# Regrouping the first transfers of an eight-core decoder-layer kernel

## The chip, the cores and the metric

The kernel runs on the 8 cores of one Trainium2 chip. The metric is the device time of the slowest core, in microseconds (us), as a median over runs. Every core has its own 16 DMA engines; cores 0 and 1, 2 and 3, 4 and 5, 6 and 7 are neighbours, and "even" and "odd" cores below are the first and the second of such a pair.

## The reference, cut to what matters

One layer of a decoder on x of 512 rows by 1024 columns, float32:

```
h = rms_norm(x, attn_norm)                       # 1024 gains
proj = h @ w_in                                  # q, k, v of three mixers, a low-rank gate, three merge gates
y_a = sliding_window_attention(rope(norm(qa)), rope(norm(ka)), va, sinks)
y_b = moba_attention(rope(norm(qb)), rope(norm(kb)), vb)
y_c = rms_norm(gla(qg, kg, vg, log_sigmoid(a_low @ w_alpha + b_alpha) / 16), g) * silu(r)
x = x + (sum of sigmoid(gate_i) * (y_i @ w_branch_i)) @ w_out
x = x + (silu(h2 @ w_gate) * (h2 @ w_up)) @ w_down      # h2 = rms_norm(x, ffn_norm)
```

The rotary tables need `positions`; both attentions mask the keys that a row must not see.

## The kernel before, in words

**Who does what.** Each core computes the 64 output rows that are its own. It is given 512 rows of x, transposed (its own 64 last, the rows before them ahead, padded with zeros where there are none), and computes keys and values for all 512, queries and gates for its 64. No core waits for another.

**The weights are one stream.** `PANELS` lists the panels of weights in the order of their use: kga, kb, q, gate0, kva, rqg, vg, gate1, gate2, br0, vb, br2, br1, out, then the feed-forward panels fg, fu and down. They are cut into 78 chunks of up to 1 MB, and SP's queue (L383) loads them in that order into a ring of 11 slots of 1 MB; nine further slots open later in memory that other tiles have left. A chunk is issued when the TensorE step that frees its slot is done (`pe_steps`, L378). So SP runs ahead of TensorE by the size of the ring, and what lands when is set by the stream until the ring is full, and by TensorE from there.

**Two kinds of panel.** A `kv_panel` (kga, kb, kva, vg, vb; L934) multiplies all 512 rows in split precision: for each of the 8 steps k over the 1024 columns of x, ScalarE rounds the weights to `whi` (L468) and VectorE forms the rest `ring_lo` (L645); TensorE then makes three products per block of 128 rows: rounded x by rounded weights, rest of x by rounded weights, rounded x by the weights' rest. A `pair_panel` (L980, L981) multiplies the core's 64 rows straight from the ring, its two halves side by side.

**The start.** x's k-th tile `xT[:, k, :]` (128 partitions by 512) comes in by `load_xT(k)` on SP's queue (L371), between the first chunks, after the table `XT_AFTER`. ScalarE's queue issues three small loads: `gcol`, the norm's gains (8 numbers per partition), `posi`, the positions (5 per partition), and `kmask`, one row of 512 numbers that is read once for each of the 128 partitions. ScalarE waits for `gcol`, then for each k for x's tile, scales and rounds it to `hT_h` (L477) and rounds the weights; VectorE forms the rest `hT_l` (L713) and `ring_lo`. TensorE runs 8 products of ones by ones (`WARM_UP`, L1002), then the panel kga, then kb. GpSimd builds constants, then waits for `kmask` and turns it into the masks `mask_m` and `mask_w`.

**After kb** come the panels q and gate0. In their time the gate of the linear attention is prepared: VectorE takes `la` from PSUM (L751) behind its share of kva's first four steps, which wait for the landing of the chunk kva; ScalarE does Exp and Ln, VectorE finishes `la` and only then forms `ring_lo` of kva's last four steps, for which TensorE waits. After that TensorE goes through rqg, vg, gate1, the scores and gate2 (L1162 is a small product of the window attention between two parts of gate2) to the end.

Of the kernel before, what the change touches and what calls it, by code (L numbers as in the profile page):

```python
# [124 lines left out]
XT_AFTER = {0: (1, 2), 1: (3, 4), 2: (5, 6), 3: (7,)}  # L125

WARM_UP = 8
# [8 lines left out]
Q_FG, Q_GQ, Q_GKB, Q_GKA, Q_SINK, Q_GLAG, NQ = 0, 8, 72, 136, 200, 204, 205  # L136


def build_layer(nc, x_T, x_own, pos, attn_gain, small_in, w_alpha, key_bias, weights, out):
    ctx = ExitStack()  # L140
    with ctx:
# [14 lines left out]
        def at(name, shape, dt, offset):  # L156
            return nc.alloc_sbuf_tensor_at(name, shape, dt, offset=offset)
# [25 lines left out]
        kmask = at("kmask", [P, S], F32, R_LA)  # L183
        la = at("la", [P, T + 2, GK], F32, R_LA)
# [6 lines left out]
        xT = at("xT", [P, K, S], F32, R_KB)  # L191
# [57 lines left out]
        wal = small("wal", [P, GK])  # L249

        sr = at("sr", [P, 2 * GDV], F32, R_LOW)
        ycT = at("ycT", [P, GH, OWN], F32, R_LOW + 1024)
# [8 lines left out]
        gcol = small("gcol", [P, K])  # L261
        posi = small("posi", [P, T + 1], I32)
        posf = small("posf", [P, T + 1])
        sm = small("sm", [P, NQ])
# [31 lines left out]
        xT_landed = [sem(f"xT_landed{n}") for n in range(K)]  # L296
        gain_landed, pos_landed, small_landed = sem("gain_landed"), sem("pos_landed"), sem("small_landed")
        r_ready, r2_ready = sem("r_ready"), sem("r2_ready")
        bias_landed, own_landed = sem("bias_landed"), sem("own_landed")
# [68 lines left out]
        @block.sync  # L368
        def _(sp_):
            def load_xT(k):  # L370
                sp_.dma_start(xT[:, k, :], x_T[k, :, :]).then_inc(xT_landed[k], 16)  # L371

            load_xT(0)
            for i, (first, cols) in enumerate(CHUNKS):
                s, use, dep = PLACE[i]
                if dep != AT_ONCE:

                    sp_.wait_ge(pe_steps, CHUNK_STEP[dep])  # L378
                if dep == AT["vb", 0][0] and PLACE[i - 1][2] != dep:
# [12 lines left out]
            for n in range(2):  # L392
                sp_.wait_ge(out_landed[n], 16)

        @block.gpsimd
        def _(pool):
# [14 lines left out]
            link(G.memset(ident[:, :], 0.0))  # L411
            keep(ident[:, :], ALU.not_equal, 0, -1, 1, 1.0).then_inc(consts, 1)
# [24 lines left out]
            pool.wait_ge(bias_landed, 16)  # L437
# [9 lines left out]
        def _(act):  # L447
# [155 lines left out]
        def _(dve):  # L603
# [47 lines left out]
            def angles():  # L651

                dve.wait_ge(pos_landed, 16)
                dve.wait_ge(freqs, 1)
                link(V.tensor_copy(posf[:, :], posi[:, :]))
# [22 lines left out]
            def tables():  # L678

                dve.wait_ge(small_landed, 32)  # L680
# [29 lines left out]
            dve.wait_ge(gain_landed, 16)  # L710
# [5 lines left out]
            V.tensor_tensor(hO[:, :, :], xT[:, :, PAST:S], gcol[:, :].unsqueeze(2).to_broadcast([P, K, OWN]),  # L716
# [199 lines left out]
        def _(pe):  # L916
# [110 lines left out]
            pe.wait_ge(small_landed, 32)  # L1027
# [317 lines left out]
def build_program():  # L1345
    nc = bass.Bass("TRN2", target_bir_lowering=False)

    def arg(name, shape, dt=F32, kind="ExternalInput"):
        return nc.dram_tensor(name, shape, dt, kind=kind).ap()

    build_layer(nc, arg("in_x_T", [K, P, S]), arg("in_x_own", [P, 512]),
                arg("in_pos", [P, T + 1], I32), arg("in_attn_gain", [P, K]), arg("in_small", [P, NQ]),
                arg("in_w_alpha", [P, GK]),
                arg("in_key_bias", [1, S]), arg("in_weights", [STREAM]), arg("out", [P, 512], kind="ExternalOutput"))
    return nc
# [42 lines left out]
```

## Time and profile before

| | us |
|---|---|
| median of 3 runs (251.89 to 252.67) | 252.57 |
| the profiled execution, its own time | 252.29 |
| its span, the slowest core (core 4) | 250.7 |
| spans of the eight cores | 244.1 to 250.7 |
| TensorE busy, share of the span | 91% |
| moved from HBM on that core | 76.33 MB |

The profile is of one execution; its rows are of the slowest core where no other is named. Times in it run from the first instruction of that core, so 1.59 us of the execution's own time lie outside the span. TensorE's "busy" is modelled and includes waits inside a product. "PEclk" is the clock that was granted, as a share of 2.4 GHz. The DMA share is the busy share of the 16 DMA engines.

### The profile page before, as it was taken

What the parts mean: (1) busy time and instruction counts of PE and PEld (TensorE: products, weight loads), DVE (VectorE), ACT (ScalarE), POOL (GpSimd) and SP (SyncE); (2) the same over time, 40 slices, a digit from 0 to 9 for tenths busy, and PEclk for the clock granted to TensorE, in tenths of its full rate; (3) what the DMA queues carried; (4) which work ended last, traced back from release to release, by engine and by line L of the source; (5) the groups of instructions that cost most, each with busy time, mean ns of one, the idle gap of its engine ahead of it and who ended that gap; (6) DMA issues with size and microseconds to landing.
All of it is one profiled execution on the core that took longest, in us unless ns stands there. A gap on an engine that the chain in (4) does not pass through costs nothing.

```text
span 250.7 us, 3882 instructions; the slowest of 8 cores (244.1 to 250.7 us)
## 1 busy us (share of the span) xinstructions
PE 229.4 (91%) x1316; PEld 137.2 (55%) x1317; DVE 101.5 (41%) x273; ACT 69.4 (28%) x135; POOL 9.4 (4%) x34
## 2 busy tenths in 40 slices
PE   5799979999999999999999999999999999766564
PEld 5699868633958887354438887755333334212120
DVE  1377797548899971175452220232031211000001
ACT  2387440617864233294212214001010100000000
POOL 6430000000000000000000000000000000000000
PEclk9999999999999999999999999999999999999999
DMA  5999999999999999794999999999999999999951
GB/s 110 169 320 328 348 323 342 333 332 328 316 337 341 342 322 331 241 298 191 308 295 333 324 346 333 333 337 337 350 339 345 339 331 335 315 345 341 332 243 44
DMA packets 13555, 76.84 MB, mean 307 GB/s; under 512 B 1760, under 2 KB 2272, under 8 KB 6112
## 3 DMA queue, kind: packets, MB, share of 16 engines
q1 hardware_dynamic: 13104, 76.33, 91.7%
q10 hardware_dynamic: 432, 0.27, 1.3%
q8 instruction: 11, 0.18, 0.3%
q14 instruction: 8, 0.07, 0.1%
HBM read 76.33 MB, written 0.26 MB: 306 GB/s over the span
## 4 chain that ended last, share of the span: by engine, by line
PE 53%; DMA 26%; SPq 13%; ACT 2%; DVE 2%; issue 2%; DVEq 0%; ACTq 0%
PE PS L934 28%; DMA ring<-in_weights 23%; SPq L383 13%; PE PS L980 12%; PE PS L991 3%; DMA xT<-in_x_T 3%; PE PS L1134 2%; PE PS L1214 1%; PE PS L1109 1%; PE PS L1042 1%; PE PS L1057 1%; PE PS L1183 1%; PE PS L992 1%; PE PS L981 1%; PE PS L1224 1%
## 5 line engine op out<-in xcount | busy, mean ns | idle before, releaser
L980 PE MATMUL PS<-ring,hO 128*64 128x512 f32 (+1 forms) x176 | 73.1, 567 | 0.0
L981 PE MATMUL PS<-ring,hO 128*64 128x512 f32 (+1 forms) x176 | 73.1, 567 | 0.0
L980 PEld LDWEIGHTS PS<-ring,hO 128*64 128x64 f32 x176 | 23.1, 137 | 40.7 <-issue 40.5
L934 PE MATMUL PS<-whi,hT_h 128*128 128x512 f32 (+2 forms) x144 | 39.9, 374 | 3.0 <-ACT whi L468 2.8
L934 PE MATMUL PS<-ring_lo,hT_h 128*128 128x512 f32 (+2 forms) x144 | 38.1, 360 | 1.7 <-DVE ring_lo L645 1.7
L934 PE MATMUL PS<-whi,hT_l 128*128 128x512 f32 (+2 forms) x144 | 38.4, 363 | 0.0
L934 PEld LDWEIGHTS PS<-whi,hT_h 128*128 128x128 f32 x144 | 25.4, 196 | 8.3 <-issue 5.3
L980 PE MATMUL PS<-ring,aT 128*64 128x512 f32 x44 | 20.9, 598 | 9.8 <-DMA ring<-in_weights 9.7
L468 ACT ACTIVATE whi<-ring 128x512 fp32r<-128x512 f32 (+2 forms) x40 | 20.6, 543 | 32.8 <-PE PS L934 20.6
L934 PEld LDWEIGHTS PS<-ring_lo,hT_h 128*128 128x128 f32 x144 | 25.8, 192 | 6.0 <-issue 2.3
L934 PEld LDWEIGHTS PS<-whi,hT_l 128*128 128x128 f32 x144 | 26.2, 196 | 3.8
L645 DVE TENSOR_TENSOR ring_lo<-ring,whi 128x512 fp32r<-128x512 f32 (+2 forms) x40 | 22.3, 591 | 14.9 <-ACT whi L468 14.2
L981 PEld LDWEIGHTS PS<-ring,hO 128*64 128x64 f32 x176 | 23.1, 137 | 0.0
L981 PE MATMUL PS<-ring,aT 128*64 128x512 f32 x44 | 21.2, 605 | 0.0
L980 PEld LDWEIGHTS PS<-ring,aT 128*64 128x64 f32 x44 | 5.1, 136 | 24.0 <-issue 24.0
L908 DVE COPY aT<-PS 128x256 f32<-128x256 f32 (+1 forms) x6 | 2.1, 397 | 24.9 <-PE PS L1224 24.9
L600 ACT ACTIVATE th<-PS,rr 128x512 f32<-128x512 f32 (+1 forms) x3 | 2.0, 653 | 31.6 <-PE PS L981 22.3
L713 DVE SCALAR_TENSOR_TENSOR hT_l<-xT,gcol,hT_h 128x512 fp32r<-128x512 f32 x8 | 6.1, 765 | 9.8 <-ACT hT_h L477 9.7
L913 DVE TENSOR_TENSOR x_ab<-x_ab,PS 128x256 f32<-128x256 f32 x2 | 0.8, 418 | 18.6 <-PE PS L981 18.6
L992 PE MATMUL PS<-ring,mT 128*64 128x256 f32 x32 | 7.5, 382 | 0.0
L991 PE MATMUL PS<-ring,mT 128*64 128x256 f32 x32 | 7.5, 382 | 0.0
L477 ACT ACTIVATE hT_h<-xT,gcol 128x512 fp32r<-128x512 f32 x8 | 5.8, 719 | 5.3 <-DMA xT<-in_x_T 5.2
(263 smaller groups left out, 238.6 us busy)
## 6 DMA issues: line engine op xcount, KB each, us to landing
ring<-in_weights SPq DMA_DIRECT2D x58, 1024.0 KB, 21.2
ring<-in_weights SPq DMA_DIRECT2D x12, 768.0 KB, 26.0
xT<-in_x_T SPq DMA_DIRECT2D x8, 256.0 KB, 8.4
ring<-in_weights SPq DMA_DIRECT2D x4, 512.0 KB, 10.5
ring<-in_weights SPq DMA_DIRECT2D x4, 272.0 KB, 8.3
kmask<-in_key_bias ACTq DMA_DIRECT2D x1, 256.0 KB, 9.1
x_ab<-in_x_own SPq DMA_DIRECT2D x1, 256.0 KB, 14.3
out<-x_ab SPq DMA_DIRECT2D x2, 128.0 KB, 1.8
```

What stands on the lines that cost most here:

```text
L383: sp_.dma_start(ring[s][:, 0:cols], src).then_inc(w_landed[s], 16)
L468: A(whi[n % HI_RING][:, 0:w], slot_of(name, k, 0, w), ACT.Copy).then_inc(hi_done, 1)
L477: A(hT_h[:, k, :], xT[:, k, :], ACT.Copy, scale=gcol[:, k:k + 1]).then_inc(hT_hi, 1)
L645: V.tensor_tensor(lo_of(name, k, w), slot_of(name, k, 0, w), whi[n % HI_RING][:, 0:w].bitcast(F32), ALU.subtract).then_inc(lo_done, 1)
L713: V.scalar_tensor_tensor(hT_l[:, k, :], xT[:, k, :], gcol[:, k:k + 1], hT_h[:, k, :].bitcast(F32), ALU.mult, ALU.subtract).then_inc(hT_lo, 1)
L934: return mm(PS[:, KV_BANK[name][j], c0:c0 + w], (hT_l if part == 1 else hT_h)[:, k, rows], weights_, start=k == 0 and part == 0 and not (s ...
L980: mm(PS[0:OWN, BANK[name], 0:a], lhs, slot_of(name, k, 0, a), start=k == 0, stop=k == kt - 1)
L981: mm(PS[OWN:P, BANK[name], 0:a], lhs, slot_of(name, k, a, w), start=k == 0, stop=k == kt - 1).then_inc(pe_steps, 1)
L991: mm(PS[0:OWN, bank, 0:256], lhs, slot_of(name, k, 256 * n, 256 * n + 256), start=k == 0, stop=k == kt - 1)
L992: last = mm(PS[OWN:P, bank, 0:256], lhs, slot_of(name, k, 512 + 256 * n, 768 + 256 * n), start=k == 0, stop=k == kt - 1)
L1042: mm(PS[:, 2 + t // 2, (t % 2) * GK:(t % 2 + 1) * GK], m[:, :], rows, start=n == 0, stop=n == len(parts) - 1)
L1134: last = mm(PS[r, 4, (h // 2) * GDV:(h // 2 + 1) * GDV], ex[rows, t, h * GDK:(h + 1) * GDK], vg[rows, t, h * GDV:(h + 1) * GDV], start=t = ...
```

## The change

- The norm's gains (8 columns), the positions (5) and one number (the count of keys that don't exist for this core, written three times) are put in front of x's first tile on the host: one transfer of 528 columns, `x_head`. The three loads on ScalarE's queue are gone.
- x comes in four pieces: the head with tile 0, tiles 1 and 2, tiles 3 and 4, tiles 5 to 7. Each piece is laid out so that a partition's share is contiguous. A tile may be used when its whole piece has landed.
- The key mask is made on the chip: GpSimd writes the column numbers with an iota and compares them with the count.
- ScalarE begins with an operation on the constant ones, which waits for nothing that is loaded.
- The two small loads `sm` and `wal` become one, `smalls`, issued one chunk earlier.
- Ten warm-up products take the place of eight. The tile `ycT` gets memory of its own.

```diff
-XT_AFTER = {0: (1, 2), 1: (3, 4), 2: (5, 6), 3: (7,)}
-WARM_UP = 8
+HEAD = 16
+X_PIECES = [(0, 1), (1, 3), (3, 5), (5, 8)]
+X_PIECE = {k: n for n, (a, b) in enumerate(X_PIECES) for k in range(a, b)}
+WARM_UP = 10
...
-            def load_xT(k):
-                sp_.dma_start(xT[:, k, :], x_T[k, :, :]).then_inc(xT_landed[k], 16)
+            def load_xT(n):
+                k0, k1 = X_PIECES[n]
+                if n == 0:
+                    sp_.dma_start(x_all[:, 0:HEAD + S], x_head).then_inc(xT_landed[n], 16)
+                else:
+                    src = bass.AP(x_T.tensor, (k0 - 1) * P * S, [[(k1 - k0) * S, P], [1, (k1 - k0) * S]])
+                    sp_.dma_start(xT[:, k0:k1, :].rearrange("p k s -> p (k s)"), src).then_inc(xT_landed[n], 16)
...
-                for k in XT_AFTER.get(i, ()):
-                    load_xT(k)
-                if i == 5:
-                    sp_.dma_start(sm[:, :], small_in).then_inc(small_landed, 16)
-                    sp_.dma_start(wal[:, :], w_alpha).then_inc(small_landed, 16)
+                if i + 1 < len(X_PIECES):
+                    load_xT(i + 1)
+                if i == 4:
+                    sp_.dma_start(smalls[:, :], small_in).then_inc(small_landed, 16)
...
             link(G.memset(ident[:, :], 0.0))
+            G.iota(column[:, :], pattern=[[1, S]], base=0, channel_multiplier=0, allow_small_or_imprecise_dtypes=True)
...
-            pool.wait_ge(bias_landed, 16)
+            pool.wait_ge(xT_landed[0], 16)
+            link(G.tensor_scalar(kmask[:, :], column[:, :], unseen, NEG, ALU.is_lt, ALU.mult))
...
-            act.dma_start(gcol[:, :], attn_gain).then_inc(gain_landed, 16)
-            act.dma_start(posi[:, :], pos).then_inc(pos_landed, 16)
-            act.dma_start(kmask[:, :], key_bias.to_broadcast([P, S])).then_inc(bias_landed, 16)
...
-            act.wait_ge(gain_landed, 16)
+            act.wait_ge(ones_set, 1)
+            A(rr[:, 7:8], ones[:, 0:1], ACT.Copy)
             for k in range(K):
-                act.wait_ge(xT_landed[k], 16)
+                act.wait_ge(xT_landed[X_PIECE[k]], 16)
```

SP's queue at the start of the program, before (`ring_43` and so on are slots of the ring, 544 columns are a chunk of kga):

```order
L371 DMA xT<-in_x_T 128x512
L383 DMA ring_43<-in_weights 128x544
L371 DMA xT<-in_x_T 128x512 x2
L383 DMA ring_44<-in_weights 128x544
L371 DMA xT<-in_x_T 128x512 x2
L383 DMA ring_45<-in_weights 128x544
L371 DMA xT<-in_x_T 128x512 x2
L383 DMA ring_46<-in_weights 128x544
L371 DMA xT<-in_x_T 128x512
L383 DMA ring_47<-in_weights 128x1024
L383 DMA ring_48<-in_weights 128x1024
L387 DMA sm<-in_small 128x205
```

And with the change:

```order
L376 DMA x_all<-in_x_head 128x528
L391 DMA ring_43<-in_weights 128x544
L379 DMA x_all<-in_x_T 128x1024
L391 DMA ring_44<-in_weights 128x544
L379 DMA x_all<-in_x_T 128x1024
L391 DMA ring_45<-in_weights 128x544
L379 DMA x_all<-in_x_T 128x1536
L391 DMA ring_46<-in_weights 128x544
L391 DMA ring_47<-in_weights 128x1024
L395 DMA smalls<-in_small 128x464
```

Seven loads of x tiles behind the first have become three, at the same places between the chunks, and the small load stands ahead of the second chunk of kb.

ScalarE at the start of the program, before:

```order
L456 DMA gcol<-in_attn_gain 128x8
L457 DMA posi<-in_pos 128x5
L458 DMA kmask<-in_key_bias 128x512
L477 ACTIVATE hT_h<-xT,gcol 128x512
L468 ACTIVATE whi_85<-ring_43 128x272
```

And with the change:

```order
L480 ACTIVATE rr<-ones 128x1
L483 ACTIVATE hT_h<-x_all 128x512
L473 ACTIVATE whi_85<-ring_43 128x272
```

The three loads are gone from ScalarE's queue, and a one-column operation stands ahead of the first rounding of x.

## Rows read from the trace of the kernel before

**Rows 1.** Spans and granted clock of the eight cores.
```profile
core 0: 249.4 us, clock 0.999
core 1: 246.0 us, clock 0.993
...
core 4: 250.7 us, clock 1.000
core 5: 244.1 us, clock 0.999
core 6: 248.5 us, clock 0.999
core 7: 246.0 us, clock 0.986
```

**Rows 2.** Core 4 in stretches: PE, PEld, DVE, ACT, POOL, clock, DMA share, GB/s.
```profile
15.00:95.00 80.00, 78.30 (x435) 57.51 (x434) 62.87 (x146) 39.27 (x70) 0.70 (x1) 1.00 1.00 332
99.50:102.50 3.00, 3.00 (x16) 1.19 (x14) 0.00 (x0) 2.12 (x4) 0.00 (x0) 1.00 0.49 164
116.00:118.50 2.50, 2.50 (x22) 1.05 (x19) 0.84 (x4) 0.59 (x1) 0.00 (x0) 1.00 0.00 0
120.00:240.00 120.00, 109.86 (x661) 55.26 (x657) 23.40 (x62) 12.01 (x24) 0.00 (x0) 1.00 1.00 334
```

**Rows 3.** Core 5, the same view of one stretch.
```profile
116.00:118.50 2.50, 2.50 (x17) 1.19 (x17) 1.79 (x4) 0.69 (x2) 0.00 (x0) 1.00 0.96 393
```

**Rows 4.** Core 4, DMA queues from 2 to 15 us: packets, MB, share.
```profile
q1 hardware_dynamic: 1238, 2.32, 69.2%
q10 hardware_dynamic: 432, 0.27, 24.5%
```

**Rows 5.** Core 5, the same view and stretch.
```profile
q1 hardware_dynamic: 1726, 3.26, 90.0%
q10 hardware_dynamic: 432, 0.27, 7.5%
```

**Rows 6.** Core 4, ScalarE's timeline at the start: start, length, instruction, idle before.
```profile
4.69 1.28 ACT L477 ACT_TABLE_LOAD   x1 [4.69 <-DMA gcol<-in_attn_gain]
5.99 0.72 ACT L477 ACTIVATE hT_h<-xT,gcol 128x512 fp32r<-128x512 f32 x1
7.01 0.43 ACT L468 ACTIVATE whi<-ring 128x272 fp32r<-128x272 f32 x1 [0.30 <-DMA ring<-in_weights]
```

**Rows 7.** Core 4, the loads of x: shortest, median, longest to landing.
```profile
DMA to landing us min/median/max: 3.3/8.4/10.8
```

**Rows 8.** Core 4, TensorE's timeline: warm-up, first products, a wait at 37 us.
```profile
1.47 3.75 PE L1002 MATMUL PS<-ones 128*128 128x128 f32 x16 [1.47 <-DVE ones L633]
8.74 1.11 PE L934 MATMUL PS<-whi,hT_l 128*128 128x272 f32 x4
14.37 0.67 PE L934 MATMUL PS<-whi,hT_l 128*128 128x272 f32 x4
37.20 1.16 PE L934 MATMUL PS<-ring_lo,hT_h 128*128 128x512 f32 x4 [1.38 <-DVE ring_lo L645]
```

**Rows 9.** Core 4, timelines around kva: ScalarE, TensorE, and L1162.
```profile
55.62 1.34 ACT L468 ACTIVATE whi<-ring 128x256 fp32r<-128x256 f32 x4 [5.08 <-DMA ring<-in_weights]
66.40 0.47 PE L934 MATMUL PS<-ring_lo,hT_h 128*128 128x256 f32 x2 [0.32 <-DVE ring_lo L645]
122.61 1.15 PE L1162 MATMUL PS<-pwT,kva 128*64 128x64 f32 x32
```

**Rows 10.** Core 5, the same three places.
```profile
53.12 1.33 ACT L468 ACTIVATE whi<-ring 128x256 fp32r<-128x256 f32 x4 [5.40 <-DMA ring<-in_weights]
63.91 0.47 PE L934 MATMUL PS<-ring_lo,hT_h 128*128 128x256 f32 x2 [0.63 <-DVE ring_lo L645]
120.11 1.15 PE L1162 MATMUL PS<-pwT,kva 128*64 128x64 f32 x32
```

**Rows 11.** Core 4, GpSimd's first mask operation.
```profile
11.31 0.50 POOL L408 TENSOR_SCALAR_AFFINE_SELECT kmask<-kmask 64x64 f32<-64x64 f32 x1 [2.67 <-DMA kmask<-in_key_bias]
```

More of the change, by code:

```diff
@@ L135, with build_layer @@
 SS_Q = T * HEADS
-Q_FG, Q_GQ, Q_GKB, Q_GKA, Q_SINK, Q_GLAG, NQ = 0, 8, 72, 136, 200, 204, 205
-def build_layer(nc, x_T, x_own, pos, attn_gain, small_in, w_alpha, key_bias, weights, out):
+Q_FG, Q_GQ, Q_GKB, Q_GKA, Q_SINK, Q_GLAG, NS = 0, 8, 72, 136, 200, 204, 208
+def build_layer(nc, x_head, x_T, x_own, small_in, weights, out):
     ctx = ExitStack()
@@ L189, in build_layer @@
         invf = at("invf", [P, HD // 2], F32, R_LA + 4096 + 2560)
-        xT = at("xT", [P, K, S], F32, R_KB)
+        x_all = at("x_all", [P, HEAD + K * S], F32, R_KB - HEAD * 4)
+        xT = x_all[:, HEAD:].rearrange("p (k s) -> p k s", k=K)
+        gcol, posi, unseen = x_all[:, 0:K], x_all[:, K:K + T + 1].bitcast(I32), x_all[:, K + T + 1:K + T + 2]
         kb = at("kb", [P, T, HEADS, HD], F32, R_KB)
@@ L260, in build_layer @@
         stq = small("stq", [P, HD])
-        gcol = small("gcol", [P, K])
-        posi = small("posi", [P, T + 1], I32)
         posf = small("posf", [P, T + 1])
-        sm = small("sm", [P, NQ])
+        smalls = small("smalls", [P, NS + GK])
+        sm, wal = smalls[:, 0:NS], smalls[:, NS:NS + GK]
         mask_m = small("mask_m", [P, S], BF16)
@@ L295, in build_layer @@
         w_landed = [sem(f"w_landed{s}") for s in range(ALL_SLOTS)]
-        xT_landed = [sem(f"xT_landed{n}") for n in range(K)]
-        gain_landed, pos_landed, small_landed = sem("gain_landed"), sem("pos_landed"), sem("small_landed")
+        xT_landed = [sem(f"xT_landed{n}") for n in range(len(X_PIECES))]
+        small_landed = sem("small_landed")
         r_ready, r2_ready = sem("r_ready"), sem("r2_ready")
-        bias_landed, own_landed = sem("bias_landed"), sem("own_landed")
+        own_landed = sem("own_landed")
         out_landed = [sem(f"out_landed{n}") for n in range(2)]
@@ L1026, in _ @@
             pe.wait_ge(low_out, 1)
[L1027 removed]
+            pe.wait_ge(small_landed, 16)
             pe.wait_ge(kb_out, T)
@@ L1349, in arg @@
         return nc.dram_tensor(name, shape, dt, kind=kind).ap()
[L1351 to L1354, printed above, removed]
+    build_layer(nc, arg("in_x_head", [P, HEAD + S]), arg("in_x_T", [(K - 1) * P * S]), arg("in_x_own", [P, 512]),
+                arg("in_small", [P, NS + GK]), arg("in_weights", [STREAM]), arg("out", [P, 512], kind="ExternalOutput"))
     return nc
@@ L1372 @@
         a(ffn_norm).reshape(K, P).T, np.concatenate([rows(swa_q_norm, OWN), rows(moba_q_norm, OWN)], 0),
-        rows(moba_k_norm, P), rows(swa_k_norm, P), sinks, a(gla_out_norm).reshape(P, 1)], 1)
+        rows(moba_k_norm, P), rows(swa_k_norm, P), sinks, a(gla_out_norm).reshape(P, 1),
+        np.zeros((P, 3), np.float32)], 1)
     w_alpha = np.zeros((T, 32, GK), np.float32)
@@ L1385 @@
         pos = np.concatenate([pos_padded[seen].reshape(T, P), np.tile(positions[own], 2).reshape(1, P)], 0)
-        bias = np.zeros((1, S), np.float32)
-        bias[0, 0:PAST - c * OWN] = NEG
+        x_T = x_padded[seen].T.reshape(K, P, S)
+        head = np.concatenate([a(attn_norm).reshape(K, P).T, a(pos.T).astype(np.int32).view(np.float32),
+                               np.full((P, HEAD - K - T - 1), PAST - c * OWN, np.float32), x_T[0]], 1)
+        pieces = [x_T[k0:k1].transpose(1, 0, 2).reshape(-1) for k0, k1 in X_PIECES[1:]]
         maps.append({
-            "in_x_T": a(x_padded[seen].T.reshape(K, P, S)),
+            "in_x_head": a(head), "in_x_T": np.concatenate(pieces),
             "in_x_own": a(x[own].reshape(OWN, 2, 512).transpose(1, 0, 2).reshape(P, 512)),
-            "in_pos": a(pos.T), "in_attn_gain": a(a(attn_norm).reshape(K, P).T), "in_small": packed,
-            "in_w_alpha": w_alpha, "in_key_bias": bias, "in_weights": weights})
+            "in_small": np.concatenate([packed, w_alpha], 1), "in_weights": weights})
     res = run_bass_kernel_spmd(build_program(), maps, core_ids=list(range(NCORES)))
```

13 lines of the change are left out of this document (6 added, 7 removed).

## The prediction, made before the changed kernel had run

> **What bounds the kernel now.** I read the spans of the cores first, because the metric is the slowest of eight. They fall into two groups: the even cores take 248.5 to 250.7 us, the odd ones 244.1 to 246.0 [rows 1]. The means of the four pairs run from 247.7 us (cores 0 and 1) to 247.25 us (cores 6 and 7), with 247.4 us for cores 4 and 5: almost one number. So the slowest core stands 3.3 us above a level, 247.4 us, that every pair shares, and the question is what splits the pairs.
>
> Second, busy time by stretches. On core 4 the DMA engines are full from 15 to 95 us at 332 GB/s and from 120 to 240 us at 334 GB/s. Between them they run out of work twice: share 0.49 from 99.5 to 102.5 us, 0.00 from 116 to 118.5 us [rows 2]. There SP has issued all that fits, and the next chunk waits for TensorE. The end is thus set in two steps: TensorE's progress up to about 120 us says when the stream may go on, and what is left of the stream takes the rest at a fixed rate. TensorE in turn waits near 66 us for the rests of kva's weights [rows 9, 10]. That wait ends a chain of ScalarE and VectorE work that begins with the landing of the chunk kva: 55.62 to 66.40 us on core 4 is 10.78 us, 53.12 to 63.91 on core 5 is 10.79 us. The landing is a matter of bytes moved since the start. So a microsecond saved in the stream's first 15 us should pass through the landing of kva, the chain, TensorE up to L1162, the end of the second dip, and the last chunk.
>
> Third, the queues at the start. From 2 to 15 us core 4 moved 2.32 MB on SP's queue and core 5 moved 3.26 MB. The three loads of ScalarE's queue, the same 432 packets and 0.27 MB on both, held 24.5% of core 4's DMA engines and 7.5% of core 5's [rows 4, 5], that is 3.2 and 1.0 us of all sixteen. The 0.94 MB that core 4 lacks are 2.8 us at 332 GB/s, and kva's weights are used 2.50 us later there, L1162 begins 2.50 us later [rows 9, 10]. The broadcast of `kmask` is nearly all of that queue's bytes. It is therefore my cause of the split, and the change removes it.
>
> **The change, part by part.**
>
> *ScalarE's three loads go.* A lower bound of the gain: SP's queue gets the freed share at the bytes per share that it had. Core 4: 2.32 x 93.7 / 69.2 = 3.14 MB, 0.82 MB more, 2.5 us at 332 GB/s. Core 5: 3.26 x 97.5 / 90.0 = 3.53 MB, 0.27 MB more, 0.8 us. The mean of the pair is 1.65 us. An upper bound: the rate of later, 332 GB/s, from 2.6 us on, gives 4.1 MB, so 5.4 us for core 4 and 2.5 us for core 5, a mean of 3.95 us. I take 3.75 MB, a little over half way from the mean lower value, 3.34 MB, to the upper: core 4 gains 1.43 MB or 4.3 us, core 5 0.49 MB or 1.5 us, a mean of 2.9 us.
>
> *The head and ScalarE's first operation.* Before, ScalarE waits to 4.69 us for the gains, loads its table in 1.28 us, and rounds x at 5.99 us [rows 6]. The first tile of x took 3.3 us at best to land, from an issue at 1.06 us, so it lay there at about 4.4 us [rows 7]. Now the table is loaded under that wait, and `hT_h` can start at 4.4 us. Its 0.26 MB are 0.8 us at 332 GB/s, so I reckon a landing as 3.6 us plus the bytes up to it at that rate. The weights' first chunk, ready at 7.01 us on core 4 [rows 6], should then land at 3.6 + 0.54/0.332 = 5.2 us. First product near 6 us instead of 7.7: about 1.5 us for TensorE at the start.
>
> *Warm-up.* Sixteen instructions take 3.75 us [rows 8], 0.234 us each, so ten products end near 1.47 + 20 x 0.234 = 6.15 us, just when the first real product could start. Cost at most 0.2 us, and the gap of 2.5 us is closed. The level of the clock is read from a group of four products: 1.11 us at first, 0.67 us by 14 us [rows 8]. The granted clock in the stretches' rows says 1.00, the level of 2.4 GHz; the long groups look like the level of 1.2 GHz. The two first steps are six such groups, at 0.44 us each 2.6 us of TensorE's time, which a start at the fast pace would save. I count none of it in the sum: TensorE's lead only lengthens its wait for kva's rests.
>
> *x in four pieces.* The bytes ahead of each chunk are the same, but tile 5 now waits for tiles 6 and 7: 0.5 MB or 1.6 us later in the order. Tiles 1 and 2 land at about 3.6 + 1.07/0.332 = 6.8 us. A step is three groups of 0.67 us that overlap, I take 1.5 us, so the first step's products end at 7.7 us or later. Tiles 5 to 7 land at about 3.6 + 2.94/0.332 = 12.5 us; TensorE asks for step 5 at 6.15 + 5 x 1.5 = 13.7 us or later. Nothing waits, with 1 us of cover; without the cover a wait of up to 1.6 us falls on TensorE alone. Four SP issues fewer save queue time that is spent ahead of a full stream: nothing.
>
> *The wait of 1.38 us at 37 us* [rows 8] is for VectorE, whose angles and sums of squares begin after kb's first weights. Those come earlier with the stream, by 4.3 us on core 4 against 1.5 us for TensorE's first product, so the wait should go. That too only adds lead.
>
> *GpSimd.* The iota (512 columns) and the comparison (512 columns) are two operations that the trace doesn't show. The nearest row, a select on 64 columns, takes 0.50 us [rows 11]; eight times that for each is 4 us, the upper bound, against nothing as the lower. I take 1 us each, nearer to the row. GpSimd waited 2.67 us for `kmask` up to 11.31 us, and is free of it now. The masks are asked for by VectorE at `la`, after 55 us: hidden with 40 us of cover. The load `smalls` has the same bytes as its two halves.
>
> *The sum.* Core 5 is the measure of an undisturbed start: kva's weights at 53.1 - 1.5 = 51.6 us; the chain of 10.79 us; TensorE goes on at 62.4 us, at L1162 at 118.6 us. It has to be there in time: on core 5 it waited 0.63 us, so it asked at 63.3 us, and 1.5 us sooner is 61.8 us, still ahead of 62.4. The even cores reach the same time, 4.0 us sooner than core 4 now. From L1162 to the end of the span core 4 took 128.1 us and core 5 124.0 us, a mean of 126.05 us: 118.6 + 126.05 = 244.7 us for both. One cost comes on top. While core 4 stood still, core 5 moved 393 GB/s instead of about 332 [rows 2, 3]; a stall of one serves the other. When both stall together that is lost: 61 GB/s x 2.5 us = 0.15 MB, 0.5 us. 245.2 us is then the level of a pair. The slowest of eight stands above it: within the even cores of rows 1 the slowest is 1.2 us over their mean of 249.5. I take 0.7 us, since the start is a source of that spread as well. Span 245.9 us, 4.8 us under 250.7. The profiled execution's own time was 252.29 us and the median is 252.57, 0.28 us more, so the change is taken from the median: 252.57 - 4.8 = 247.8 us.
>
> **A rule weighed.** The row: one core of a pair alone at 393 GB/s, both together 332 GB/s each [rows 2, 3]. The Trainium skill, HBM Reference, section "Specifications (TRN2)", says that a lone core reaches about 425 GB/s while two of a pair have about 358 each. By that rule the lost help would be 67 GB/s x 2.5 us, an estimate of 0.5 us like the row's. It speaks against the change: a pair in step has no idle partner to profit from. No sum above goes by it.
>
> **The rivals.**
>
> - *The even cores stay behind in part.* Then only the lower bound is gained: 2.5 us on core 4, 0.8 us on core 5. The pair's level is 247.4 - 1.65 + 0.3 = 246.0 us, and 2.8 - 1.7 = 1.1 us of difference at the start, against 2.8 us before, leaves two fifths of the 3.3 us, 1.3, and 0.5 us of spread: 247.8 us, a time of 249.7. For it: per share of the engines core 4 moved 3.35 MB and core 5 3.62 MB, so even cores were slower on SP's queue too. Against it: that may be the same disturbance.
> - *Nothing changes.* The slow start of the even cores has another cause, and the broadcast is slow because of it and not the reverse; the queue's 1.0 us on core 5 is won back by a larger lead and a longer stall. 252.5 us. Against it: bytes and share of the two queues add up too well.
> - *Slower.* The pairs come into step while the start gains nothing: then each core loses its partner's stalls, 61 GB/s over 2.5 us and over half of 3 us, 0.24 MB or 0.75 us, and the time is 253.3 us. It decides where the start gains less than 0.75 us. By the figures of the Trainium skill, HBM Reference, it would be an estimate of 0.8 us. Against it: a start without gain would also leave the even cores where they are, out of step.
>
> **How the numbers follow.** Forecast 0.64 with its own range 245.5 to 248.8 (the upper bound of the gain, 1.05 us more in the pair's mean and half a microsecond less spread, and 1 us of further spread); even cores behind 0.22; nothing changes 0.07; slower 0.07. A measurement tells about 0.3% or 0.75 us. Faster by more: 0.86; within it 0.07; slower 0.07. The range reaches from the forecast's low end through most of the second case: 245.5 to 250.3.
>
> **What would show it.** From 2 to 15 us there is one queue, with about 3.75 MB on all cores; ScalarE's first rounding of x starts near 4.4 us; the first product follows the warm-up at about 6.2 us without a gap; no wait at 37 us; kva's weights are rounded near 51.6 us, with a wait of TensorE for the rests behind it of more than 0.63 us; L1162 near 118.6 us on every core; even and odd spans within 1.5 us; the second dip in the stream at the same time in both cores of a pair. It would be wrong if even cores still move less than 3 MB in that stretch, if the chain behind kva is longer than 10.8 us, or if after L1162 more than 126.6 us are left.

## The result and the profile after

On one chip the changed kernel took 249.71 us and the kernel before 252.24 us, medians of ten runs each: a ratio of 0.9906 with a 95% interval of 0.9883 to 0.9928. That is 2.5 us faster by the medians and 0.94% by the ratio. The forecast was 247.8 us, 4.8 us faster: the direction came, and about half of the size. On another chip, where the kernel before takes only 248.7 us, the same kernel gave 0.9952 [0.9929, 0.9974] (the run `after_again` below), half of that again. Some executions fall into a slower state, such as three of these ten, in which two neighbouring cores ran at a lower clock and the time was 15 to 21 us longer: the two medians above include them, the ratios and everything below do not.

The profiled execution took 249.62 us. First the spans of the cores, which answer to [rows 1]:

```profile
core 0: 246.4 us, clock 1.000
core 1: 246.6 us, clock 1.000
...
core 4: 244.3 us, clock 1.000
core 5: 248.1 us, clock 0.993
core 6: 247.4 us, clock 0.986
core 7: 246.7 us, clock 0.993
```

The even cores are no longer behind the odd ones. The mean of all eight is 246.4 us, where it was 247.4 us, and the slowest stands 1.7 us over it, where it stood 3.3 us. The 2.6 us between the two spans are 1.0 us of level and 1.6 us of spread. Pairs still differ (cores 4 and 5 by 3.8 us here).

The DMA queues from 2 to 15 us, core 4 and then core 5, packets, MB and share of 16 engines, answer to [rows 4, 5]:

```profile
q1 hardware_dynamic: 1177, 3.34, 91.9%
```

```profile
q1 hardware_dynamic: 1193, 3.42, 93.8%
```

The second queue is gone, and core 4 moves a megabyte more than it did. All eight cores lie between 3.34 and 3.54 MB.

ScalarE on core 5 at the start (start, length, instruction, idle before, and what ended it):

```profile
1.41 1.28 ACT L480 ACT_TABLE_LOAD   x1 [1.41 <-DVE ones L639]
2.71 0.20 ACT L480 ACTIVATE rr<-ones 128x1 f32<-128x1 f32 x1
4.27 0.72 ACT L483 ACTIVATE hT_h<-x_all 128x512 fp32r<-128x512 f32 x1 [1.36 <-DMA x_all<-in_x_head]
4.89 0.41 ACT L473 ACTIVATE whi<-ring 128x272 fp32r<-128x272 f32 x1
9.08 0.72 ACT L483 ACTIVATE hT_h<-x_all 128x512 fp32r<-128x512 f32 x1 [3.77 <-DMA x_all<-in_x_T]
```

The table is loaded while nothing has landed yet, and the first rounding begins at 4.27 us, where core 4 began at 5.99 us [rows 6]. Then ScalarE stands still for 3.77 us, because tile 1 may be used only when the whole piece of tiles 1 and 2 is there. TensorE on the same core:

```profile
1.48 3.89 PE L1007 MATMUL PS<-ones 128*128 128x128 f32 x20 [1.48 <-DVE ones L639]
5.56 0.74 PE L939 MATMUL PS<-whi,hT_h 128*128 128x272 f32 x4 [0.19 <-ACT whi L473]
...
10.37 0.74 PE L939 MATMUL PS<-whi,hT_h 128*128 128x272 f32 x4 [3.05 <-ACT whi L473]
...
11.56 1.11 PE L939 MATMUL PS<-ring_lo,hT_h 128*128 128x272 f32 x4
12.47 1.11 PE L939 MATMUL PS<-whi,hT_h 128*128 128x272 f32 x4
```

(the first line is the warm-up, ten products of two instructions each), and the stretch behind its gap, with the granted clock as the third number from the right:

```profile
10.40:14.30 3.90, 3.90 (x21) 3.90 (x22) 3.57 (x8) 2.63 (x6) 2.67 (x6) 0.61 0.97 318
```

The gap in front of the first product has closed (2.47 us on core 4 before). A new one of 3.05 us has opened one step later, and behind it the groups of four products fall back from 0.67 to 1.11 us: the granted clock of the stretch is 0.61, mostly the level of 1.2 GHz. On all eight cores this gap is 1.0 to 3.1 us long and the next step begins at 9.7 to 10.4 us. Cores 5, 6 and 7 (gaps of 3.05, 2.33 and 2.93 us) fall back to the slow pace until 13 to 15 us; core 4, with 1.02 us, does not:

```profile
9.69 0.74 PE L939 MATMUL PS<-whi,hT_h 128*128 128x272 f32 x4 [1.02 <-ACT whi L473]
...
11.26 0.66 PE L939 MATMUL PS<-whi,hT_h 128*128 128x272 f32 x4
```

Of the clock the Trainium skill, TensorE: Matmul & The Clock Gate, section "What's actually happening", says that the throttled state is the default and activity lifts it. The rows of core 5 agree: the pace that it had by 6 us was lost again in a gap. But the length of the gap alone does not decide it. Core 3 stood for 2.39 us, longer than core 6, and its next groups take 0.66 to 0.68 us:

```profile
10.06 0.74 PE L939 MATMUL PS<-whi,hT_h 128*128 128x272 f32 x4 [2.39 <-ACT whi L473]
10.64 0.66 PE L939 MATMUL PS<-whi,hT_l 128*128 128x272 f32 x4
```

The places around kva, which answer to [rows 9, 10]: ScalarE's rounding on core 5, and L1162 of before, now L1167, on core 5; then TensorE's wait for the rests and L1167 on core 4.

```profile
52.15 1.33 ACT L473 ACTIVATE whi<-ring 128x256 fp32r<-128x256 f32 x4 [3.66 <-DMA ring<-in_weights]
120.05 1.15 PE L1167 MATMUL PS<-pwT,kva 128*64 128x64 f32 x32
```

```profile
62.59 0.47 PE L939 MATMUL PS<-ring_lo,hT_h 128*128 128x256 f32 x2 [0.16 <-DVE ring_lo L651]
118.82 1.15 PE L1167 MATMUL PS<-pwT,kva 128*64 128x64 f32 x32
```

kva's weights are rounded between 51.5 and 52.5 us on all cores. But the wait of TensorE behind them is 0.16 us on core 4, 0.32 and 0.34 us on cores 1 and 2, and nothing on the other five. Where there is no wait, TensorE itself comes as late as the rests or later. How much later is read from the distance between the rounding of kva's weights and L1167: it is 67.0 to 67.1 us on cores 0 to 4, but 67.9, 68.4 and 67.5 us on cores 5, 6 and 7, the three with the slow groups. In the profile before it was 67.0 us on six cores, 68.0 us on core 2 and 67.7 us on core 7. Every core that shows the wait has 67.0 us. So that is the length of the chain, and what is above it is TensorE's own lateness. Core 5 reaches L1167 at 120.05 us, where it stood at 120.11 us before: this core has gained nothing there.

The stream's second dip, core 4 and then core 5; the last three numbers are clock, DMA share and GB/s:

```profile
114.50:116.00 1.50, 1.50 (x12) 1.01 (x13) 0.79 (x2) 0.90 (x2) 0.00 (x0) 1.00 0.93 393
116.00:117.50 1.50, 1.50 (x8) 0.43 (x6) 1.50 (x4) 0.00 (x0) 0.00 (x0) 1.00 0.97 399
```

```profile
114.50:116.00 1.50, 1.50 (x16) 0.78 (x13) 0.28 (x1) 0.67 (x1) 0.00 (x0) 1.00 0.00 0
116.00:117.50 1.50, 1.50 (x12) 0.76 (x12) 0.79 (x3) 0.62 (x2) 0.00 (x0) 1.00 0.68 235
120.00:238.00 118.00, 107.20 (x649) 54.40 (x646) 21.00 (x58) 12.00 (x24) 0.00 (x0) 1.00 1.00 333
```

The cores of this pair do not dip together: core 4 runs at 393 GB/s while core 5 stands still, as in [rows 2, 3] with the roles exchanged. Cores 0 and 1 do: from 112 to 115 us the DMA share of both lies between 0.52 and 0.79, and neither stands still. Afterwards the rate is what it was.

GpSimd's two new operations (core 5):

```profile
1.41 0.56 POOL L419 IOTA column<- 128x512 f32 x1
...
8.66 1.99 POOL L446 TENSOR_SCALAR kmask<-column,x_all 128x512 f32<-128x512 f32 x1 [0.24 <-POOL cmask L441]
```

2.55 us in all, and nobody waits for them.

### The profile page after: what moved, and what is told of

Read it like the earlier page. It is cut to its first block, busy times and chain, and to the rows that moved or that the text cites. A ratio compares the mean times of both kernels' runs of the same rounds, so it can differ in the third digit from the quotient of the medians.

```text
span 248.1 us, 3886 instructions; the slowest of 8 cores (244.3 to 248.1 us)
## 1 busy us (share of the span) xinstructions
PE 228.3 (92%) x1321; PEld 136.9 (55%) x1321; DVE 101.4 (41%) x273; ACT 69.1 (28%) x136; POOL 11.1 (4%) x36
## 4 chain that ended last, share of the span: by engine, by line
PE 69%; DMA 16%; SPq 12%; issue 1%; DVE 1%; ACT 0%; DVEq 0%; ACTq 0%
PE PS L939 34%; PE PS L985 20%; DMA ring<-in_weights 16%; SPq L391 12%; PE PS L996 3%; PE PS L1139 2%; PE PS L1219 1%; PE PS L1114 1%; PE PS L986 1%; PE PS L1047 1%; PE PS L1188 1%; PE PS L1062 1%; PE PS L997 1%; PE PS L1229 1%; PE PS L1117 0%
## 5 line engine op out<-in xcount | busy, mean ns | idle before, releaser
L939 PE MATMUL PS<-whi,hT_h 128*128 128x512 f32 (+2 forms) x144 | 39.3, 369 | 3.2 <-ACT whi L473 3.2
L985 PEld LDWEIGHTS PS<-ring,aT 128*64 128x64 f32 x44 | 5.1, 136 | 24.5 <-issue 24.5
L718 DVE SCALAR_TENSOR_TENSOR hT_l<-x_all,hT_h 128x512 fp32r<-128x512 f32 x8 | 6.1, 767 | 8.1 <-ACT hT_h L483 8.1
L483 ACT ACTIVATE hT_h<-x_all 128x512 fp32r<-128x512 f32 x8 | 5.7, 715 | 7.2 <-DMA x_all<-in_x_T 5.9
```

The source lines that it names most:

```text
L718: V.scalar_tensor_tensor(hT_l[:, k, :], xT[:, k, :], gcol[:, k:k + 1], hT_h[:, k, :].bitcast(F32), ALU.mult, ALU.subtract).then_inc(hT_lo, 1)
L939: return mm(PS[:, KV_BANK[name][j], c0:c0 + w], (hT_l if part == 1 else hT_h)[:, k, rows], weights_, start=k == 0 and part == 0 and not (s ...
L985: mm(PS[0:OWN, BANK[name], 0:a], lhs, slot_of(name, k, 0, a), start=k == 0, stop=k == kt - 1)
```

## The experiments

Each was timed in five rounds against the kernel before on the same chip. The chip of the result above is A, the experiments ran on two others, B and C. "Mean" is the mean span of the eight cores, "slowest" the largest, "pair" the mean absolute difference within a pair, each averaged over the executions that the ratio counts. "kva" is the start of the rounding of kva's weights and "L1162" the start of that product, both averaged over the eight cores of one profiled execution (the line number shifts with each kernel); L1162 less kva is 67.0 us where TensorE is nowhere late.

| kernel, chip | ratio [95%] | mean | slowest | pair | kva | L1162 |
|---|---|---|---|---|---|---|
| before, B and C | 1 | 244.6 to 244.7 | 247.2 to 247.7 | 4.0 to 4.2 | | |
| mask_on_chip, B | 0.9892 [0.9863, 0.9920] | 243.5 | 245.3 | 2.1 | 51.7 | 119.2 |
| broadcast_back, B | 1.0032 [1.0013, 1.0052] | 246.2 | 248.8 | 3.6 | 52.7 | 121.2 |
| eight_tiles, B | 0.9902 [0.9868, 0.9936] | 243.4 | 245.4 | 2.1 | 51.3 | 118.4 |
| warm8, B | 0.9947 [0.9922, 0.9972] | 244.2 | 246.3 | 2.3 | 50.9 | 118.8 |
| after_again, C | 0.9952 [0.9929, 0.9974] | 244.1 | 246.1 | 2.3 | 51.1 | 119.0 |
| tile1_alone, C | 0.9953 [0.9932, 0.9974] | 243.8 | 246.0 | 2.1 | 51.6 | 118.7 |
| warm18, C | 0.9923 [0.9894, 0.9952] | 243.9 | 245.3 | 1.3 | 51.3 | 118.6 |
| extra_load, C | 1.0041 [1.0020, 1.0061] | 246.5 | 248.1 | 1.8 | 52.0 | 121.1 |
| mask_full_rows, C | 0.9987 [0.9965, 1.0010] | 244.9 | 247.0 | 1.9 | 53.1 | 120.3 |
| eight_warm18, C | 0.9893 [0.9862, 0.9923] | 243.3 | 244.8 | 1.7 | 51.6 | 118.7 |
| eight_warm14, C | 0.9909 [0.9880, 0.9938] | 243.4 | 245.2 | 2.1 | 51.1 | 118.4 |
| mask_warm18, C | 0.9909 [0.9882, 0.9935] | 243.7 | 245.1 | 1.6 | 51.7 | 119.0 |

L1162 orders the large differences: the three experiments at 120.3 us or later are the slowest three. Differences of under 1 us in it do not show in the times: `mask_on_chip` with 119.2 us is as fast as `eight_tiles` with 118.4 us. It is read from one execution of each.

### The mask alone, and everything but the mask

`mask_on_chip` is the kernel before with the iota and the comparison; the count of missing keys rides with the gains, and eight tiles, three places of x's loads and eight warm-up products stay.

```diff
+            G.iota(column[:, :], pattern=[[1, S]], base=0, channel_multiplier=0, allow_small_or_imprecise_dtypes=True)
...
-            pool.wait_ge(bias_landed, 16)
+            pool.wait_ge(gain_landed, 16)
+            link(G.tensor_scalar(kmask[:, :], column[:, :], unseen, NEG, ALU.is_lt, ALU.mult))
...
-            act.dma_start(kmask[:, :], key_bias.to_broadcast([P, S])).then_inc(bias_landed, 16)
```

> The kernel before with one part of the change: the mask row is no longer read 128 times from HBM, GpSimd builds it from a count that rides with the gains (9 columns instead of 8). Everything else, eight tiles of x and the small loads on ScalarE's queue, as before. Theory (the broadcast splits the pairs): the even cores' bytes on SP's queue from 2 to 15 us rise from 2.3-2.45 MB to over 3.2 MB, even and odd no longer differ, the slowest span falls to about 248 us and the time to 249.7 us, all of the change's gain. Rival (the regrouping of x and the small loads carry it): the even cores stay under 2.8 MB, the time is within 0.3% of before.

`broadcast_back` is the changed kernel with the mask loaded again by the broadcast, on ScalarE's queue.

```diff
-            link(G.tensor_scalar(kmask[:, :], column[:, :], unseen, NEG, ALU.is_lt, ALU.mult))
+            pool.wait_ge(bias_landed, 16)
...
+            act.dma_start(kmask[:, :], key_bias.to_broadcast([P, S])).then_inc(bias_landed, 16)
```

> The changed kernel with the broadcast of the mask row back on ScalarE's queue, and no iota and comparison on GpSimd; the rest as changed. Theory: the even cores fall back to 2.5 MB or less on SP's queue from 2 to 15 us, and the time goes back to 252 us or more, since the second piece of x (0.5 MB) waits behind a halved stream. Rival (regrouping carries the gain): even cores stay over 3 MB, the time stays under 250.5 us.

The mask alone gives 0.9892, at least all that the change gives. Everything but the mask gives 1.0032: slower than before, as expected. The queues of core 0 and of core 1 in `broadcast_back`, 2 to 15 us:

```profile
q1 hardware_dynamic: 1163, 3.31, 82.5%
q10 hardware_dynamic: 144, 0.26, 8.4%
```

```profile
q1 hardware_dynamic: 994, 2.82, 77.8%
q10 hardware_dynamic: 144, 0.26, 15.7%
```

The split of the pairs is back, and this time cores 1, 2, 5 and 6 are the ones that suffer, with 2.7 to 2.8 MB on SP's queue where I had expected 2.5 MB or less, and on the even cores. On core 1 x's first tile is late by 4 us:

```profile
8.32 0.72 ACT L482 ACTIVATE hT_h<-x_all 128x512 fp32r<-128x512 f32 x1 [5.26 <-DMA x_all<-in_x_head]
```

So "even" and "odd" was an accident of the profile that I had: on chip B the kernel before has its slow core now first, now second in a pair, from execution to execution, and the signed differences average out to under 1 us where the absolute one is 4.2 us.

### The pieces of x

`eight_tiles` is the changed kernel with x in eight loads, placed as before.

```diff
-X_PIECES = [(0, 1), (1, 3), (3, 5), (5, 8)]
+X_PIECES = [(k, k + 1) for k in range(K)]
+XT_AFTER = {0: (1, 2), 1: (3, 4), 2: (5, 6), 3: (7,)}
...
-                if i + 1 < len(X_PIECES):
-                    load_xT(i + 1)
+                for n in XT_AFTER.get(i, ()):
+                    load_xT(n)
```

> The changed kernel with x in eight tiles again, in the order of before; the head, the mask, the small load and ten warm-up products as changed. If the grouping of x helps the stream (fewer and longer rows at the start): bytes from 2 to 15 us fall by 0.1 MB or more and the time is 0.5 us longer. Rival, that it costs TensorE a wait for tile 1 until the piece of tiles 1 and 2 has landed (8.8 to 9.1 us): tile 1 is rounded up to 1 us sooner, the time is 0 to 0.5 us shorter. No effect at all would say that TensorE's start is covered.

It gives 0.9902, and on the same chip `warm8`, which has the four pieces, 0.9947: the intervals overlap by a little, so this pair alone does not settle it. The stream did not lose by it: 3.22 to 3.62 MB from 2 to 15 us. What the trace shows is TensorE's start. TensorE on core 5:

```profile
8.77 0.74 PE L940 MATMUL PS<-whi,hT_h 128*128 128x272 f32 x4 [0.60 <-ACT whi L474]
...
63.28 0.48 PE L940 MATMUL PS<-ring_lo,hT_h 128*128 128x256 f32 x2 [1.37 <-DVE ring_lo L652]
```

Step 1 begins at 8.77 us instead of 10.37 us, there is no slow group behind it on any core, and TensorE arrives early enough at kva to wait 1.37 us for the rests. Core 5 is the one whose kva lands last; the other seven show no wait, but on all eight L1162 follows kva's rounding by 67.0 to 67.3 us, where `warm8` has 67.3 to 68.9 us. So TensorE's lateness is gone. That this makes the whole difference in time is not shown: L1162 is 0.4 us sooner than in `warm8`, the time 1.0 us shorter.

`tile1_alone` gives tile 1 a piece of its own and leaves the rest in pairs:

```diff
-X_PIECES = [(0, 1), (1, 3), (3, 5), (5, 8)]
+X_PIECES = [(0, 1), (1, 2), (2, 4), (4, 6), (6, 8)]
```

> The changed kernel with x in five pieces, tile 1 alone and then 2-3, 4-5, 6-7, so that step 1 no longer waits for tile 2. If TensorE's gap after the first step (it ends near 8 us, step 1 starts at 9.7 to 10.4 us) sets its later place: the gap shrinks by 0.8 us or more, L1162 comes about 0.8 us sooner, the time is 0.3 to 0.8 us shorter than the changed kernel's. Rival (the landing of kva's chunk and the chain behind it bind, since TensorE already waits there for up to 0.34 us): no difference beyond 0.3 us.

0.9953, the same as the changed kernel beside it (0.9952), and not the 0.3 to 0.8 us less that I gave it if the gap set TensorE's later place. Step 1 begins sooner, but a second gap stands one step on, as its TensorE on core 5 shows:

```profile
8.68 0.74 PE L939 MATMUL PS<-whi,hT_h 128*128 128x272 f32 x4 [1.27 <-ACT whi L473]
...
11.56 0.74 PE L939 MATMUL PS<-whi,hT_h 128*128 128x272 f32 x4 [1.14 <-ACT whi L473]
```

The trace does not say why the time stayed. It is of the fastest of the twelve executions (245.75 us, the median is 247.6 us), and in it TensorE is hardly late at kva (67.0 to 67.3 us to L1162 on all cores), while kva itself is rounded 0.5 us later than in `after_again`.

### The warm-up

`warm8` and `warm18` are the changed kernel with another number (`WARM_UP = 10` to 8 and to 18), `after_again` is the changed kernel itself on chip C.

> The changed kernel with 8 warm-up products instead of 10. If the warm-up's length matters only through the pace of the first products: more cores show groups of 1.1 us in the first two steps, TensorE is up to 1.5 us later on these, and the time is 0 to 0.5 us longer. Rival (TensorE's early lead is covered by the wait for the rests of kva's weights): no difference that can be measured.

> The changed kernel unaltered, as the measure for the others of this set, on the same chip as they. 0.9906 of before was measured on another chip, and the mask alone gave 0.9892: if the other parts of the change are worth nothing, 0.989 to 0.991 again.

> The changed kernel with 18 warm-up products. TensorE starts the first step near 7.8 us instead of near 6 us, but step 1 has to wait for its piece of x until 9.7 us anyway, and no slow groups of 1.1 us should be left. If slow groups cost: the spread of L1162 over the cores (1.2 us now) shrinks and the time is up to 0.5 us shorter. Rival, that TensorE's pace in the first steps is covered: the same time.

Eight products (0.9947) or ten (0.9952, on chip C) make no difference that these runs can tell. The 0.9952 of `after_again` misses the 0.989 to 0.991 that I expected if the rest of the change is worth nothing; the pieces of x cost something. Eighteen products give 0.9923, overlapping with 0.9952. Core 6 shows the difference, first in `after_again`, with the clock of the stretch behind the gap:

```profile
11.05 1.25 PE L939 MATMUL PS<-whi,hT_h 128*128 128x272 f32 x4 [2.74 <-ACT whi L473]
12.09 1.11 PE L939 MATMUL PS<-whi,hT_l 128*128 128x272 f32 x4
```

```profile
11.00:14.00 3.00, 2.95 (x13) 2.98 (x14) 3.00 (x6) 2.71 (x6) 1.96 (x5) 0.50 0.98 319
```

and in `warm18`:

```profile
9.70 0.75 PE L939 MATMUL PS<-whi,hT_h 128*128 128x272 f32 x4 [1.04 <-ACT whi L473]
10.29 0.66 PE L939 MATMUL PS<-whi,hT_l 128*128 128x272 f32 x4
```

With ten products the first step runs early and leaves a gap of 2.74 us, behind which the granted clock is 0.50. With eighteen the first step begins 1.2 us later, the gap shrinks to 1.04 us, and every group takes 0.66 us. None of `warm18`'s eight cores has a slow group. Nor has any of the three other kernels with 18 or 14 products. That the shorter gap is what did it is not shown, since a long gap alone does not bring the slow groups: core 6 of `warm8` waits 2.84 us and keeps its pace,

```profile
10.03 0.74 PE L939 MATMUL PS<-whi,hT_h 128*128 128x272 f32 x4 [2.84 <-ACT whi L473]
10.61 0.67 PE L939 MATMUL PS<-whi,hT_l 128*128 128x272 f32 x4
```

and so does core 3 of `extra_load` below, with 3.19 us.

### What early bytes cost

`extra_load` is the changed kernel with one load of 0.52 MB more, issued behind the first chunk of weights, read from the start of the weights into memory that is free, and used by nobody. ScalarE waits for its landing before its squares, and the trace shows no idle time there.

```diff
+                if i == 0:
+                    src = bass.AP(weights.tensor, 0, [[1024, P], [1, 1024]])
+                    sp_.dma_start(kT[:, 0:2, :].rearrange("p k s -> p (k s)"), src).then_inc(extra_landed, 16)
```

> The changed kernel with one load more, 0.52 MB in rows of 4 KB right behind the first chunk of weights, into memory that nothing reads; ScalarE waits for it only ahead of its squares. It costs the stream 1.6 us at 332 GB/s at the start. Theory, that a microsecond lost in the first 15 us passes through to the end one for one: kva's weights are rounded 1.6 us later, L1162 1.3 to 1.6 us later, and the time is 1.6 us longer than the changed kernel's (0.6 to 0.7%). Rival, that TensorE's own work binds up to L1162 and the stream has slack: less than 0.5 us.

1.0041 against 0.9952 on the same chip: 1.8 us in the median, 2.2 us by the ratios, 2.4 us in the mean of the cores, for bytes that are 1.6 us at 332 GB/s. It prices the start: a microsecond there is a bit more than a microsecond at the end. But the way is not the one that I had drawn, in which kva's weights are rounded 1.6 us later. Core 5, TensorE and then ScalarE at kva:

```profile
11.21 0.75 PE L943 MATMUL PS<-whi,hT_h 128*128 128x272 f32 x4 [3.61 <-ACT whi L476]
```

```profile
52.60 1.33 ACT L476 ACTIVATE whi<-ring 128x256 fp32r<-128x256 f32 x4 [3.26 <-DMA ring<-in_weights]
```

kva's weights are only some 0.9 us later in the mean, while L1162 is 2.1 us later (121.1 against 119.0). TensorE begins step 1 at 11.1 to 11.8 us, and seven cores have slow groups behind it. From kva's rounding to L1162 it takes 69.0 us in the mean, where `after_again` takes 67.9 us and the chain alone 67.0 us. So a little over half of the 2.1 us goes through TensorE's start.

### Repeated reading or bytes

`mask_full_rows` is the kernel before with the mask's row stored 128 times in HBM, so that each partition reads a row of its own. The bytes, the packets and the queue stay.

```diff
-            act.dma_start(kmask[:, :], key_bias.to_broadcast([P, S])).then_inc(bias_landed, 16)
+            act.dma_start(kmask[:, :], key_bias).then_inc(bias_landed, 16)
```

> The kernel before, with the mask row stored 128 times in HBM, so that the load on ScalarE's queue moves the same 0.26 MB but reads no address twice. It tells apart what of the broadcast does the harm. Theory A (the repeated reading of one 2 KB row): the queue's share from 2 to 15 us falls to about 7% on all cores, no core of a pair is behind, the time is 0.99 of before or 0.25 MB (0.8 us) above the kernel with the mask on the chip. Theory B (any 0.26 MB on a second queue at that time): the slow core of each pair stays below 2.9 MB on SP's queue, and the time stays within 0.3% of before.

The queues of core 0 and of core 1, 2 to 15 us:

```profile
q1 hardware_dynamic: 1605, 3.00, 86.4%
q10 hardware_dynamic: 432, 0.27, 8.4%
```

```profile
q1 hardware_dynamic: 1697, 3.21, 87.3%
q10 hardware_dynamic: 432, 0.27, 12.5%
```

No core loses 24.5% of its engines as core 4 did [rows 4]; the least is 8.0% and the most 12.5%, SP's queue has 3.00 to 3.29 MB on every core, and the difference within a pair falls from 4.2 to 1.9 us. So it was the reading of one row by 128 partitions that split the pairs. But the time is the same, 0.9987 [0.9965, 1.0010]: the mean of the cores is 0.2 us higher and the slowest 0.4 us lower. Closing the split is worth little by itself. What pays is that the load is not there: `mask_on_chip`, on chip B, has a mean 1.2 us below its kernel before, for bytes that are 0.8 us at 332 GB/s.

### Combinations

`eight_warm18` and `eight_warm14` are `eight_tiles` with 18 and 14 warm-up products, `mask_warm18` is `mask_on_chip` with 18.

> The changed kernel with x in eight tiles and 18 warm-up products, the two edits that shortened it apart. If TensorE's pace and gaps at the start are what they save: no group of 1.1 us, no idle gap over 1 us, L1162 near 118.3 us on all cores, ratio to before 0.988 to 0.990. If they save the same microseconds, no better than eight tiles alone (0.990) or a little worse, as the first step starts near 7.8 us instead of 6.

> The same with 14 warm-up products, which end near 6.7 us where the pace rises at about 5.5 us and near 8 us where it does not. Expected between eight tiles with 10 and with 18: ratio 0.988 to 0.991, no slow group after the warm-up on most cores.

> The kernel before with the mask built on the chip and 18 warm-up products instead of 8, nothing else of the change: the small loads and the eight tiles stay. With 8 products its first steps ran in groups of 1.1 us up to 12 us on seven of eight cores. If the pace counts: no slow group, L1162 sooner by 0.5 us or more, ratio 0.986 to 0.989. Rival (covered): 0.989 as with 8.

0.9893, 0.9909 and 0.9909: no different from `mask_on_chip` and `eight_tiles`. In `mask_warm18` TensorE waits 0.36 to 1.30 us for kva's rests on five cores, so there the chain behind kva sets L1162 and a still faster TensorE start would add nothing. Against `mask_on_chip` its slow groups are gone, L1162 is only 0.3 us sooner where I had expected 0.5 us or more, and the time is the same. `eight_warm18` [0.9862, 0.9923] lies below the changed kernel [0.9929, 0.9974], each against the kernel before on chip C: x in single tiles together with a longer warm-up is worth about 0.6% over the change as it was made. `eight_warm18` and `mask_on_chip` are the best versions that I have, 1.1% under the kernel before.

## Why the prediction was right, and where it was not

**The broadcast as the cause of the split: right.** Removed, the second queue and the even-odd pattern go; put back, they return with other cores; with the row stored 128 times, the pair difference falls to 1.9 us although the bytes stay.

**ScalarE's start: right.** First rounding at 3.9 to 5.0 us over the cores (forecast 4.4), table load under the wait, first product at 5.3 to 6.3 us (6.2), no wait near 37 us on seven of eight cores, 0.57 us on core 2.

**Megabytes in the start: too high.** 3.34 to 3.54 MB instead of 3.75, near the mean lower value of the working (3.34) and not half way up. That is 257 to 272 GB/s over the 13 us; the stream does not go at 332 GB/s from 2.6 us on. The first landing was placed well all the same (4.4 us, measured 3.9 to 5.0), that of tiles 1 and 2 was placed some 2 us too early.

**"Nothing waits, with 1 us of cover": the step that failed.** It placed tiles 1 and 2 at 6.8 us; they were rounded at 8.4 to 9.1 us, and TensorE stood for 1.0 to 3.1 us. The true cost of the pieces lies in the second step, not in tiles 5 to 7, where I had looked for it.

**"I count none of it in the sum": failed in part.** I held TensorE's pace to be free because it would only lengthen its wait for kva's rests. The chain itself was as forecast: 10.79 us from kva's rounding to the rests on the three cores that show the wait, 67.0 us from kva's rounding to L1162. But the wait was at most 0.34 us, and on cores 5, 6 and 7 TensorE came later than the chain, by 0.9, 1.4 and 0.5 us: the gap and the 1.11 us groups had used up its lead. L1162 came at 119.4 us in the mean, not at 118.6. Of these 0.8 us TensorE's lateness is 0.4 us in the mean of eight cores; the other 0.4 us is kva's weights, rounded at 52.0 us in the mean and not at 51.6, which belongs to the megabytes.

The lead of 0.6 us was a slip in the working besides. It moved core 5 by the 1.5 us that core 4's first product gains. Core 5's first product stood at 6.74 us before:

```profile
6.74 0.74 PE L934 MATMUL PS<-whi,hT_h 128*128 128x272 f32 x4 [1.66 <-ACT whi L468]
7.32 0.67 PE L934 MATMUL PS<-whi,hT_l 128*128 128x272 f32 x4
```

From there to the forecast 6.15 us are 0.6 us, and with them TensorE asks at 62.7 us, after the rests at 62.4 us: no lead at all. These rows also show core 5 at the fast pace already, so it had no slow groups to win back, and in the profile before only three of the eight cores show a wait for kva's rests. The wait "of more than 0.63 us" does not follow from the sum either, which gives 0.6 us.

**From L1162 to the end: half a microsecond too little.** 127.0 us in the mean (before 126.05, forecast 126.55). It is over the 126.6 us that the prediction had named as a sign of being wrong. The term for the lost help of a stalled partner had the right sign, but the pairs came into step only in part: cores 0 and 1 dipped together, while core 4 still moved 393 GB/s while core 5 moved nothing. On chip B the stretch took 124.6 us in `broadcast_back`, where the pairs are split, and 124.8 to 125.2 us in the three kernels without the broadcast. That agrees with a term of this size, from one execution each, and does not explain the 0.5 us more on chip A.

**The spread: 1.7 us instead of 0.7.** This is the largest miss. Of the 4.8 us of forecast gain 2.6 were spread that should have closed; 1.6 us closed. I took the slowest core's height over the level for the work of one cause, while pairs of cores differ by about 2 us in random direction without it. On chip C the height falls only from 2.6 us to 2.0 us, and `mask_full_rows` shows that the pair difference can be halved for 0.4 us. (Within the even cores of rows 1 the slowest is 1.1 us over a mean of 249.6, not 1.2 over 249.5; nothing hangs on that.)

Together: 0.8 + 0.45 + 1.0 = 2.25 us, the 4.8 us forecast less the 2.6 us between the two spans. The result lies in the range of 245.5 to 250.3 us, but outside the forecast's own range of 245.5 to 248.8 us, whose low end goes 0.75 us below what its named terms give (246.25 us). It lies at the time of the rival in which the even cores stay behind in part, 249.7 us, by coincidence: in that rival even cores were still last, and here they are not.

**The change's parts.** The removal of the mask's load is the whole gain. The head, ScalarE's earlier start, the joined small load and the two warm-up products together give nothing that can be measured (`eight_tiles` 0.9902, `mask_on_chip` 0.9892); one by one only the warm-up was tried. The four pieces seem to cost about 0.5%, by 0.9902 against the 0.9947 of `warm8` and the 0.9952 of `after_again`; only together with the warm-up is that clear of the intervals.

**What stays open.** Which core of a pair the broadcast holds back, and why the pairs still part by 2 us, was not tried. Why `mask_full_rows` has no lower mean than the kernel before, though no core is held back, is not known either: kva's weights are rounded at 53.1 us in it, against 51.7 us in `mask_on_chip`, and there is no profile of the kernel before on chip C to set beside it. Nor is it known which gaps cost TensorE its fast clock. On chip A the change gave 0.94% and on chip C 0.48%, with intervals that just miss each other; no run tells why.

## What to carry to other kernels

A load in the start of a stream-bound kernel can cost more than its bytes (1.8 to 2.4 us here for 1.6 us of them), because TensorE's first steps wait as well; a small table that can be computed on the chip should be. When the first tiles are grouped into larger loads, work out the landing of the whole piece for the second step with the rate of the first microseconds, not that of the full stream, and look at what a gap there does to the granted clock. Where a sum declares an engine's speed free because it waits later, write down the lead it has on each core, from that core's own rows, and subtract every new gap from it.

## What the runs showed of the hardware

- One 2 KB row read by 128 partitions held 24.5% of core 4's DMA engines over 13 us for 0.27 MB and 7.5% of core 5's; with 128 rows stored, 8.0 to 12.5% on all cores. (The 0.27 MB include the gains and the positions.) One core of each pair suffers; in the profile before it was the even ones, in that of `broadcast_back` cores 1, 2, 5 and 6.
- From 5 to 9 us the changed kernel's core 5 moved between 158 and 325 GB/s in each microsecond although its DMA engines were 88 to 103% busy, and 333 GB/s in the full stream.
- TensorE can lose the fast clock in the first gap after its warm-up: 0.50 granted on core 6 of `after_again` from 11 to 14 us behind a gap of 2.74 us, 1.00 on core 6 of `warm18` behind one of 1.04 us. The gap's length is not enough to tell: 2.84 us (`warm8`, core 6) and 3.19 us (`extra_load`, core 3) left it fast.
- GpSimd's iota of 128x512 took 0.56 us, a comparison and product of 128x512 with a number per partition 1.99 us.
